# Weight casts of the first tile, and its convolution, in a streaming encoder layer

## The edit

Block 0 is packed in two halves and cast in two DMAs, into the space of the up results `rb`; blocks 5, 6 and 7 of tile 0 are cast into other parts of `rb` (L83 holds it). Their DMAs wait for earlier DMAs (`paced`) instead of for a ring slot. No block is cast to the scratch directly any more: blocks 13 to 20 are cast into the ring in tile 0, and 15 and 18 also in later tiles. `LATE` moves every store of an up block one tile later. The convolution of channel block 3 goes wholly to VectorE, and blocks 0 and 2 get the same priority.

```diff
-DIRECT = range(13, 21)
-LATE = {5: 1, 8: 1, 11: 1, 6: 2, 9: 2, 12: 2, 7: 3, 10: 3}
-SHARE = 22
+LATE = {5: 2, 8: 2, 11: 2, 15: 2, 6: 3, 9: 3, 12: 3, 7: 4, 10: 4, 18: 4}
...
-            self.dma_free = max(self.dma_free, q.free) + op.mb / 0.3
+            self.dma_free = max(self.dma_free, q.free) + op.mb / 0.29
...
         def paced(w):
-            r = [flow[-2]] if len(flow) >= 2 else []
+            lag = 2 if len(flow) < 5 else 3
+            r = [flow[-lag]] if len(flow) >= lag else []
...
+        def weights(key, b, j):
+            v = ring_vals[key]
+            flat = v[0] if isinstance(v, tuple) else v.ap[:]
+            vals = (v[1][4 * (j // 2):4 * (j // 2) + 4] if b == 0 else v[1]) if isinstance(v, tuple) else [v]
+            if b == 0:
+                w = flat.rearrange("p (h a n) -> p h a n", h=2, a=8)[:, j // 2]
+                j = j % 2
+            else:
+                w = flat.rearrange("p (a n) -> p a n", a=8)
+            return (lambda k: w[:, k, j * 128:(j + 1) * 128]), vals
...
         def ring_thread(order):
             for key, b, uses, kind in order:
-                if kind == "direct":
-                    yield from cast_store(b)
-                    continue
...
+                elif isinstance(v, tuple):
+                    flat, vals = v
+                    for h in range(2 if b == 0 else 1):
+                        n = 2048 if b == 0 else 4096
+                        w = vals[4 * h:4 * h + 4] if b == 0 else vals
+                        r = paced(w[0])
+                        yield Op(pool, 0.6, lambda e: e.dma_start(out=flat[:, h * n:(h + 1) * n], in_=wblk[b][:, h * n:(h + 1) * n]), r, w,
+                                 prio=0, sem="load2", mb=n * 2.1 / 4096)
+                    if b == 0:
+                        S.spawn(scratch_rb(flat, vals))
                 else:
-                    r = paced(v) if key[0] in ("f", 0) else []
+                    r = paced(v) if key[0] in ("f", 0) and b < 5 else []
                     yield Op(pool, 0.6, lambda e: e.dma_start(out=v.ap[:], in_=wblk[b]), r, [v], prio=0, sem="load2", mb=2.1)
                     if kind == "store":
                         S.spawn(scratch_store(v, b))
...
-    (in glu)    S.spawn(self.conv0_pool(1, 0, KC, self.acc[1]) if c == 1 else self.conv0_dve(c))
+    (in glu)    S.spawn(self.conv0_pool(1) if c == 1 else self.conv0_dve(c))
...
     def conv0_dve(self, c):
-                n = SHARE if c == 3 else KC
+                pr = 9.5 if c == 3 else 9
-                for k in range(n):
+                for k in range(KC):
-                                 rd + [p], [o], 9 + 0.1 * c)
+                                 rd + [p], [o], pr)
-                if n < KC:
-                    ...      # the sum of the two parts of channel block 3 (L698)
     def conv0_pool(self, c):
-                if c == 1:
-                    S.spawn(self.prep(c))
-                    S.spawn(self.conv0_pool(3, SHARE, KC, self.part))
+                S.spawn(self.prep(c))
...
     (in yrow)
-  e.dma_start(out=dst, in_=x5.ap[0:n, :]), [x5], [], 2, sem="store", mb=0.53)
+  e.dma_start(out=dst, in_=x5.ap[0:n, :]), [x5], [], 2, sem="store", mb=0.53, late=12.0)
...
+        rbflat = rb[:].rearrange("p a n -> p (a n)")
+        order = [(None, 0, 0, "xT")]
         for b in range(3):
             order.append((("f", b), b, 8, "store"))
         order.append((None, 1, 0, "xT"))
-        order.append(((0, 3), 3, t0.nch, "store"))
-        for b in DIRECT[:1]:
-            order.append((None, b, 0, "direct"))
-        order.append(((0, 4), 4, t0.nch, "store"))
-        for b in DIRECT[1:5]:
-            order.append((None, b, 0, "direct"))
-        mixed = {6: 18, 8: 19, 10: 20}
+        for b in range(3, 5):
+            order.append(((0, b), b, t0.nch, "store"))
...
-                k = LATE.get(b, -1)
+                k = LATE.get(b, 0)
                 order.append(((i, b), b, 4 if b < 13 else t.nch, "load" if i > k else "store" if i == k else "cast"))
-                if i == 0 and b in mixed:
-                    order.append((None, mixed[b], 0, "direct"))
...
-            if key is not None:
+            if key == ("f", 0):
+                ring_vals[key] = (rbflat[:, 0:4096], [Val(RB[k], 5) for k in range(8)])
+            elif key in ((0, 5), (0, 6), (0, 7)):
+                k0 = 8 * (b - 4)
+                ring_vals[key] = (rbflat[:, k0 * 512:k0 * 512 + 4096], [Val(RB[k], 4) for k in range(k0, k0 + 8)])
+            elif key is not None:
                 ring_vals[key] = Val(RING, uses + (1 if kind == "store" else 0))
...
+                if i == 4:
+                    S.spawn(state_loads())     # the sample stream's histories, loaded at the start before
...
     blocks = [cut(wi, 0, j * 512) for j in range(3)]
+    blocks[0] = blocks[0].reshape(128, 8, 2, 256).transpose(0, 2, 1, 3).reshape(128, 4096)
```

More of the change, by code:

```diff
@@ L440, in ring_thread, with scratch_rb @@
                         S.spawn(scratch_store(v, b))
+        def scratch_rb(flat, vals):
+            yield Op(sp, 0.06, lambda e: e.dma_start(out=wscr[0], in_=flat), vals, [wsv[0]], prio=1, sem=dsem(), mb=1.05)
         def scratch_store(v, b):
@@ L444, in scratch_store @@
                      sem=s_rst[RING.index(v.phys)], mb=1.05)
-        def cast_store(b):
-            r = paced(wsv[b])
-            yield Op(pool, 0.6, lambda e: e.dma_start(out=wscr[b], in_=wblk[b]), r, [wsv[b]], prio=0, sem=dsem(), mb=2.1)
         def group(out_fn, out, items, dur, over=None, first=True, last=True):
@@ L493, in __init__ @@
                 self.go = 0
-                self.part = Val(ACC[3], 1)
                 r0 = self.off
@@ L552, in inproj @@
                 T = self.T
-                v = ring_vals[key]
-                w3 = lambda: v.ap[:].rearrange("p (a n) -> p a n", a=8)
                 for j in range(4):
@@ L557, in inproj @@
                     self.bk[(b, j)] = o
-                    items = [(lambda j=j, k=k: w3()[:, k, j * 128:(j + 1) * 128], lambda k=k: self.xk[k], [v, self.xTv[k]])
+                    wf = ring_vals[key]
+                    vs_ = (wf[1][4 * (j // 2):4 * (j // 2) + 4] if b == 0 else wf[1]) if isinstance(wf, tuple) else [wf]
+                    items = [(lambda j=j, k=k: weights(key, b, j)[0](k), lambda k=k: self.xk[k], vs_ + [self.xTv[k]])
                              for k in range(8)]
@@ L587, in glu @@
                 if self.m == 0:
-                    S.spawn(self.conv0_pool(1, 0, KC, self.acc[1]) if c == 1 else self.conv0_dve(c))
+                    S.spawn(self.conv0_pool(1) if c == 1 else self.conv0_dve(c))
                     if c == 3:
@@ L685, in conv0_dve @@
                         o = Val(C, 1)
-                        yield Op(dve, dv(T, 5), lambda e: e.tensor_scalar(out=o.ap[:, 0:T], in0=src.ap[:, 0:T], scalar1=wk,
-                                                                          scalar2=pcol(P_CB, c), op0=ALU.mult, op1=ALU.add),
-                                 rd, [o], 9 + 0.1 * c)
+                        yield Op(dve, tap(T) + 0.05, lambda e: e.tensor_scalar(out=o.ap[:, 0:T], in0=src.ap[:, 0:T], scalar1=wk,
+                                                                               scalar2=pcol(P_CB, c), op0=ALU.mult, op1=ALU.add),
+                                 rd, [o], pr)
                     else:
@@ L691, in conv0_dve, with conv0_pool @@
                         yield Op(dve, tap(T), lambda e: e.scalar_tensor_tensor(out=o.ap[:, 0:T], in0=src.ap[:, k:k + T], scalar=wk,
-                                                                                 in1=p.ap[:, 0:T], op0=ALU.mult, op1=ALU.add),
-                                 rd + [p], [o], 9 + 0.1 * c)
+                                                                               in1=p.ap[:, 0:T], op0=ALU.mult, op1=ALU.add),
+                                 rd + [p], [o], pr)
                     p = o
-                if n < KC:
[L696 to L699, removed]
                 S.spawn(self.prep(c))
-            def conv0_pool(self, c, k0, k1, out):
+            def conv0_pool(self, c):
                 T, src = self.T, self.v[c]
                 rd = [self.v[c], self.vh[c], cv["params"]]
-                acc_ = None
-                for k in range(k0, k1):
+                p = None
+                for k in range(KC):
                     wk = params[:, P_CW + c * KC + k:P_CW + c * KC + k + 1]
@@ L712, in conv0_pool @@
                                                                    scale=wk), rd, [o], 7)
[L713 to L726, removed]
-                if c == 1:
-                    S.spawn(self.prep(c))
-                    S.spawn(self.conv0_pool(3, SHARE, KC, self.part))
+                    if k:
+                        w = self.acc[c] if k == KC - 1 else Val(ACC[c], 1)
+                        w.over = p if k > 1 else None
```

(33 more changed lines are left out.)

## The program it belongs to

```python
z = x @ w_in + b_in                       # 1024 -> pool input u 512 | conv value a 512 | conv gate g 512
v = a * jax.nn.sigmoid(g)
d = trailing_mean(u, windows 2/4/8/16) - u                # 128 channels for each window
mix = concat([(d @ w_pool per group) * pool_scale,
              silu(layer_norm(causal_depthwise_conv(v, 31 taps) + conv_b))])
h = layer_norm(alpha * x + mix @ w_out + b_out)
y = layer_norm(alpha * h + jnp.square(jax.nn.relu(h @ w_up)) @ w_down)      # 1024 -> 4096 -> 1024
```

## Where the time went without the edit

| what | value |
|---|---|
| time, median of 3 (lowest, highest) | 2591.78 us (2589.52, 2618.45) |
| profiled execution: time, span of slowest core | 2592.71 us, 2591.7 us |
| spans of cores 0 to 7 | 2563.8, 2565.4, 2591.3, 2591.4, 2572.0, 2564.7, 2586.8, 2591.7 us |
| granted clock of cores 0 to 7 | 0.98, 0.979, 0.968, 0.968, 0.977, 0.98, 0.97, 0.968 |
| TensorE, VectorE, GpSimd, ScalarE busy | 2462.4, 1886.3, 1311.3, 1212.2 us |
| longest wait of TensorE up to 420 us | 51.4 us, for the convolution (L698) |

### One profiled run, no edit

The page is one execution under the profiler, slowest core; times in us unless marked ns, Lnnn a source line. Parts: engine busy times, 40 slices in busy tenths (PEclk is TensorE's granted clock), DMA queues, the critical chain, the costliest instruction groups (busy, mean ns, idle before and its releaser), DMA issues.

```text
span 2591.7 us, 39428 instructions; the slowest of 8 cores (2563.8 to 2591.7 us)
## 1 busy us (share of the span) xinstructions
PE 2462.4 (95%) x11908; PEld 1150.3 (44%) x11908; DVE 1886.3 (73%) x3162; ACT 1212.2 (47%) x1929; POOL 1311.3 (51%) x1073
## 2 busy tenths in 40 slices
PE   4188999999999999999999999999999999999998
PEld 1033444444444444444444444444444444454645
DVE  5794386794968779595977869596886959693761
ACT  3453153552725445272635537263544627353533
POOL 3953065380835528082653819164471907365444
PEclk9597889999999999999999999999999999999999
DMA  9899388694856547474644647464564746465676
GB/s 194 148 130 209 117 168 235 154 245 158 228 179 190 186 147 234 146 234 147 204 171 146 230 146 231 147 218 167 157 218 146 228 146 221 147 210 174 218 255 229
DMA packets 78848, 483.17 MB, mean 186 GB/s; under 512 B 11792, under 2 KB 12048, under 8 KB 29488
## 3 DMA queue, kind: packets, MB, share of 16 engines
q1 hardware_dynamic: 71056, 423.46, 47.4%
q0 software_dynamic: 6864, 54.56, 14.4%
q10 hardware_dynamic: 720, 2.62, 0.4%
HBM read 487.73 MB, written 55.82 MB: 210 GB/s over the span
## 4 chain that ended last, share of the span: by engine, by line
PE 89%; DMA 5%; DVE 3%; issue 1%; POOL 1%; ACT 0%; DVEq 0%; SPq 0%; POOLq 0%; ACTq 0%
PE bank L463 87%; DVE bank L691 2%; DMA sb_wring<-wblk 2%; DMA wscr<-wblk 2%; PE bank L931 1%; DMA sb_wring<-wscr 1%; DMA yp<-sb_xr 1%; PE bank L800 1%; PE bank L797 1%; POOL sb_ptmp L622 0%; POOL sb_xr L901 0%; DVE sb_stat L992 0%; DVE sb_xr L990 0%; POOL sb_xr L903 0%; POOL sb_dbf L637 0%
## 5 line engine op out<-in xcount | busy, mean ns | idle before, releaser
L754 DVE SCALAR_TENSOR_TENSOR bank<-sb_vext,sb_params,bank 128x512 f32<-128x512 f32 (+1 forms) x1856 | 1169.5, 717 | 0.2
L463 PE MATMUL bank<-sb_hT,sb_wring 128*128 128x512 bf16 (+2 forms) x4448 | 930.3, 372 | 43.9 <-DMA sb_wring<-wblk 34.7
L463 PE MATMUL bank<-sb_wring,sb_rb 128*128 128x512 bf16 (+1 forms) x4160 | 919.2, 383 | 0.0
L463 PEld LDWEIGHTS bank<-sb_hT,sb_wring 128*128 128x128 bf16 x4448 | 438.8, 99 | 532.0 <-issue 88.1
L463 PEld LDWEIGHTS bank<-sb_wring,sb_rb 128*128 128x128 bf16 (+1 forms) x4160 | 408.3, 98 | 501.8 <-issue 44.9
L913 POOL TENSOR_TENSOR sb_stat<-sb_stat,sb_cst 128x1 f32<-128x1 f32 x130 | 71.9, 553 | 1003.3 <-DVE sb_stat L911 1003.1
L968 ACT ACTIVATE sb_rtmp<-bank 128x512 f32<-128x512 f32 (+2 forms) x544 | 309.0, 570 | 199.4 <-PE bank L463 195.4
L969 ACT ACTIVATE sb_rb<-sb_rtmp 128x512 bf16<-128x512 f32 (+2 forms) x544 | 323.6, 604 | 41.6 <-ACT sb_rtmp L968 2.6
L463 PE MATMUL bank<-sb_xT,sb_wring 128*128 128x512 bf16 (+2 forms) x1536 | 329.3, 370 | 1.4 <-DMA sb_xT<-xpt 1.4
L990 DVE TENSOR_TENSOR sb_xr<-bank,sb_xr 128x512 f32<-128x512 f32 x130 | 89.6, 689 | 306.8 <-PE bank L463 306.8
L463 PE MATMUL bank<-sb_wring,sb_mix 128*128 128x512 bf16 (+1 forms) x1040 | 233.3, 385 | 0.3
(11 more groups left out here) (81 smaller groups left out, 1758.1 us busy)
## 6 DMA issues: line engine op xcount, KB each, us to landing
sb_wring<-wscr SPq DMA_DIRECT2D x326, 1024.0 KB, 5.0
sb_xr<-xp SPq DMA_DIRECT2D x64, 512.0 KB, 9.5
yp<-sb_xr SPq DMA_DIRECT2D x64, 512.0 KB, 9.1
sb_wring<-wblk POOLq DMA_DIRECT2D x28, 1024.0 KB, 14.7
sb_xT<-xpt POOLq DMA_DIRECT2D x14, 1024.0 KB, 14.4
wscr<-sb_wring SPq DMA_DIRECT2D x13, 1024.0 KB, 17.8
wscr<-wblk POOLq DMA_DIRECT2D x8, 1024.0 KB, 14.2
sb_row<-rows ACTq DMA_DIRECT2D x5, 512.0 KB, 25.5
```

The costliest lines, as they stand in the source:

```text
L463: ins = q.eng.matmul(o, l(), r(), start=first and i == 0, stop=last and i == len(items) - 1)
L754: yield Op(dve, tap(Tp), lambda e: e.scalar_tensor_tensor(out=o.ap[:, 0:Tp], in0=src.ap[:, k:k + Tp], scalar=wk, in1=p.ap[:, 0:Tp], op0=AL ...
```

## Timing with the edit

The edit saved 1.1% of the run time.

| | before | changed |
|---|---|---|
| median of all runs, first measurement (4 each) | 2592.16 us | 2562.34 us |
| median of the undisturbed runs, first measurement | 2591.8 us | 2560.5 us |
| profiled execution: time, span of the slowest core | 2592.71 us, 2591.7 us | 2564.19 us, 2563.1 us |
| spans of the eight cores | 2563.8 to 2591.7 us | 2548.3 to 2563.1 us |
| mean granted clock of the cores | 0.968 to 0.980 | 0.980 to 0.983 |

The ratio was 0.9885 [0.9863, 0.9908] in the first measurement, 0.9959 [0.9944, 0.9974] in the second and 0.9970 [0.9959, 0.9981] in the third. The second measurement, the third and that of the first four experiments were made on three different chips; which chip the first was made on is not on record.

The account below looks back on a forecast made before the run. TensorE was taken to bound the kernel, busy for 2462 of 2592 us. The terms 9 + 15 - 6 + 13 = 31 us gained gave a forecast of 2561 us, range 2532 to 2588.

Parts of the forecast that it names:

- The clock term: Down products on slow cores, at a clock of 0.81: shorter gaps may spare them this; half counted, 13 us gained.
- The earlier start: Before the first tile's up products: TensorE waits less for the convolution and the pooling windows; 9 us gained.
- GpSimd's eight additions: Fourth channel block's convolution: GpSimd loses eight additions of about 1.1 us each, so the pooling windows end earlier.
- VectorE, which was to break even: First tile's convolution: nine taps of about 0.86 us come back, offset by an earlier chain start and less latency.
- The latency saved: VectorE's convolution: two alternating chains take about 0.1 us of latency from each of some 30 taps.
- The up products: First tile, 80 us against 56 at full speed with two cast waits: three resident up blocks gain 15 us.
- The loss by casts: Ring casts moved into the first tile and 14 added in the next four, nearly full tiles: 6 us lost.
- The rival in which each of them stalls TensorE for 7.2 us: Tiles after the first: 14 added casts cost 100 us against 24 gained, no clock back, 2668 us; slower 0.02.

Follow-up runs that it names:

- the first four experiments: Convolution alone on the kernel before; changed kernel with old convolution, blocks 5 to 7 in ring slots, or old LATE: 2573.2, 2574.0, 2566.1, 2564.0 against 2578.6 us.

## Review

### Why the sum came out right and its terms did not

**The outcome.** The first measurement gained 30 us (2592.2 to 2562.3 us; ratio 0.9885). About 11 us of it are the schedule of the first tile: the four undisturbed cores span 2566.5 us before in the mean and the cores of the changed kernel 2555.1 us (in tile 0 the up products start 9.3 us earlier and take 21.3 us less, as their waits for weight casts are gone, and the down products, which now wait, give back 19.9), and in two later measurements, each on a chip of its own, the unaltered kernels lay 11.1 and 8.1 us apart (2577.3 to 2566.2, 2575.4 to 2567.3). The other 19 us are a stretch of 160 us in which four cores of the kernel before had TensorE at a clock of 0.81: the slowest of them spans 2591.7 us and the slowest of the other four 2572.0. No core of the changed kernel had it. The kernel before didn't have it in any of its 40 undisturbed runs on three chips later (no core's mean clock under 0.976; 0.968 to 0.970 on the four cores with the stretch). What caused the stretch stays open.

**The clock term (13 us, as half of a chance): no run shows that the change made this gain.** The prediction took it that the gaps between the up products may bring the 0.81 and that shorter gaps may spare it. All four cores do have it after a wait for a cast: 7.3 and 6.7 us on cores 6 and 7, 3.5 and 4.1 us on cores 2 and 3, each followed by 3 to 4 us at a clock of 0.5 and 4 to 7 us at 1.00. But a gap alone doesn't bring it. Cores 0 to 5 had waits of 6.1 to 7.5 us at the same place in tile 0 and came back to 1.00; the changed kernel's core 7 still waits 4.9 and 9.8 us for casts among the down products and comes back each time; and with only the casts of blocks 13 to 20 straight to HBM put back the changed kernel waits up to 10.8 us in the up products with every core at a mean clock of 0.978 or above. The three undisturbed runs of the kernel before lay within 3 us of each other (2589.5 to 2592.5 us), so the stretch probably came in each, though only one has its cores on record. Whether the changed schedule avoids it, or missed it by luck in its three undisturbed runs, stays open: later the kernel before never showed it. The Trainium skill (TensorE: Matmul & The Clock Gate, Seeing it yourself) describes a peak-current limiter that takes a whole die to 13/16 of the clock when three of its cores run dense matmuls. The level agrees (0.81, between the engine's two levels of 1.2 GHz and 2.4 GHz); the extent of this stretch does not, as two cores of each die had it and the other two ran the same products at 1.00, and after it all eight ran dense matmuls at a mean of 0.99 or 1.00 to the end.

**The earlier start (9 us) was right, 9.3 us in the mean (11.0 on core 0), by a partly different path.** GpSimd's eight additions were worth what was said: with the old convolution put back the pooling products end at 112.2 us instead of 103.3 (cores 7 and 0). But TensorE then waits for the convolution's normalised results (7.2 us, until 114.7), so of these 9 us only about 4 reach the output projection, and 3.4 the up products, which start at 150.4 us in the mean with the old convolution and the new casts, against 156.3 before and 147.0 in the changed kernel. The other 6 us belong to the rest of the change (block 0 in halves, the order of the casts), which was not taken apart. VectorE, which was to break even, gained: the statistics start 4 us earlier (99.4 us in the mean against 103.5), of which about 2 are lost again with the old convolution put back (101.2). The latency saved was taken too small: where two chains alternate a tap took 0.66 us (34 taps in 22.5 us), where one runs alone 0.85 (20 in 17.1), so 0.19 us went from each and not 0.1.

**The up products (15 us) gained more, 21.3 us in the mean (19.3 on core 0), and not by the blocks that were laid ready.** The prediction took 80 us from a core with the stretch; the undisturbed cores took 76.5 before. It credited the three up blocks held in the up results' buffer. With them cast into the ring again the up products still run without a gap (55.3 us), the down products take 73.7 us in the mean, not more than with them (77.9), and the time was 2566.1 us against 2578.6 before, no worse than with them. What made the up products wait were the casts of blocks 13 to 20 straight to HBM, which stood between the up blocks in the queue: with these alone put back, waits of up to 10.8 us return although three blocks lie ready, the up products take 68.3 us in the mean, and the time is 2573.1 us. There each core has one long wait (7.5 to 10.8 us) where the kernel before had two (5.7 to 8.2 us); as the products also start 5.6 us later there, the share of the blocks in that is not separated.

**The loss by casts (6 us) was the term that was mis-sized most: about 20 us in tile 0.** The prediction priced the casts moved into the ring of tile 0 and those added in tiles 1 to 4 together. In tile 0 the down products grew from 58.0 to 77.9 us in the mean; on core 0 to 79.7, by waits of 4.9 and 11.4 us for casts and matmuls at a clock of 0.5 after each. The down blocks now need a free ring slot, so the DMA idles early (share 0.48 from 120 to 180 us) and is full from 180 us. GpSimd's timeline in the changed kernel shows a cast leaving every 6.9 us, each when TensorE frees a slot, while a cast takes 7.2 us of all queues:

```profile
202.26 0.53 POOL L456 DMA_DIRECT2D sb_wring<-wblk  x1 [5.84 <-PE bank L480]
209.17 0.53 POOL L456 DMA_DIRECT2D sb_wring<-wblk  x1 [6.38 <-PE bank L480]
216.08 0.53 POOL L456 DMA_DIRECT2D sb_wring<-wblk  x1 [6.38 <-PE bank L480]
```

The 14 casts added in tiles 1 to 4 cost 2 to 8 us: from tile 1's up products to the end the mean core takes 2237.0 us with the old places of the stores and 2238.7 to 2244.6 with the new ones, on several chips. By the whole span it is about 3 us (13.7 us gained over the kernel before, against 10.2 and 10.5), as the old places put two stores more into tile 0. The rival in which each of them stalls TensorE for 7.2 us, 100 us in all, is out.

So the terms were 9, 21, -20 and 19 for the clock, with 1 us gained after tile 0, where 9, 15, -6 and 13 had been said. That the sum came out right is luck: the casts gave back 14 us more than was said, the up products brought 6 us more, and the slowest cores got back about 19 us of clock where half, 13, had been counted, for a reason that no run shows. Without the stretch the same reasoning would have forecast 18 us (9 + 15 - 6) where 8 to 11 were measured.

### What to carry to other kernels

A wait that is taken out of one stage by moving its transfers comes back in the stage where those transfers are then needed; add up what the DMA has to move before each stage ends, not only what a transfer costs where it stood. Before a resident buffer gets the credit, look whether the order of the queue alone does the same. When some cores of a program span more than others at a lower clock, price the change on the mean of the undisturbed cores, not on one of them, and measure on a second chip before the rest is called a gain.

### What the runs showed of the hardware

TensorE had a third clock level, 0.81, for about 160 us on pairs of cores (2 and 3, 6 and 7) of one chip and not on their neighbours; 128 matmuls of 128x512 took 33.8 us there and 27.8 us at 1.00. The two cores of a pair fell to it together, at 227 us (6 and 7) and 371 us (2 and 3), 7 to 11 us after a wait for a cast had ended, and rose together at 388 and 530 us. In the three later measurements no core of the compared runs had it.

VectorE ran a convolution tap of 128x512 in 0.66 us where two independent chains alternated and in 0.85 us where each tap read the result of the one before.

A constant load can hold up a whole stage through an engine's order: with the eight casts of w_down blocks straight to HBM put back into the changed kernel, ScalarE of core 3 waited 41.9 us at the scaling of two rows, and the statistics behind it started up to 24 us late. The Trainium skill (TensorE: Matmul & The Clock Gate, Architectural detail: the array is 16× 32×32, not 1× 128×128) says that ScalarE's queue is strictly first in, first out; the trace agrees, since VectorE had ended the last channel block at 98.3 us and its cast ran only at 122.9 us, right behind the row's scaling at 121.8.

Eight cores that run the same program spread by 15 us in span (2548.3 to 2563.1 us) with nearly equal clocks (0.980 to 0.983); a schedule that starts a stage at 155 to 167 us instead of 146 to 149 pays for its last core, which fits that those eight casts cost 6.9 us of time (2573.1 against 2566.2) but only 2.6 us of core mean in the second measurement; in the third it was 4.0 and 2.9 us.
